# Sample attention on four column groups, and split activations at a pitch of 288 words

**Profiler page.** One profiled execution on the slowest core, in us unless ns is written; L12 is line 12 of the kernel. 1 busy time (PEld: TensorE's weight loads), 2 busy tenths in 40 slices (PEclk: granted clock), 3 DMA queues, 4 the chain that ended last, 5 costly groups with the idle time before them and its releaser, 6 DMA issues.

```text
span 1253.4 us, 25824 instructions
## 1 busy us (share of the span) xinstructions
PE 1192.2 (95%) x9113; PEld 1129.2 (90%) x9113; DVE 828.7 (66%) x1820; ACT 524.9 (42%) x821; POOL 448.3 (36%) x230
## 2 busy tenths in 40 slices
PE   7999999899699999999999999998999999999996
PEld 7997877468599999989999999998999999999995
DVE  4447716535599999984666677745666666666665
ACT  4435214413333666665444444442333333333333
POOL 2101134013266999996666666662000000000000
PEclk9998998989799999999999999998999999999998
DMA  7773666214233444444333444343555555555550
GB/s 254 247 279 120 204 214 252 84 34 160 75 134 119 168 167 163 175 161 152 136 134 134 136 140 143 134 145 136 176 182 184 178 175 183 184 179 176 181 184 35
DMA packets 54663, 201.07 MB, mean 160 GB/s; under 512 B 6208, under 2 KB 6208, under 8 KB 54240
## 3 DMA queue, kind: packets, MB, share of 16 engines
q1 hardware_dynamic: 48960, 177.30, 40.6%
q0 software_dynamic: 5376, 23.01, 5.5%
q10 hardware_dynamic: 288, 0.30, 0.1%
HBM read 197.20 MB, written 3.38 MB: 160 GB/s over the span
## 4 chain that ended last, share of the span: by engine, by line
PE 82%; issue 7%; POOL 5%; DVE 4%; ACT 2%; POOLq 0%; DMA 0%; DVEq 0%; ACTq 0%
PE psum L1641 20%; PE psum L1650 10%; PE psum L1583 8%; PE psum L1578 8%; PE psum L1579 8%; PE psum L1612 5%; PE psum L1325 5%; PE psum L1326 4%; PE psum L1329 4%; POOL w_lo L531 4%; PE psum L1486 2%; PE psum L1309 1%; PE psum L1364 1%; PE psum L1559 1%; PE psum L1538 1%
## 5 line engine op out<-in xcount | busy, mean ns | idle before, releaser
L531 POOL TENSOR_TENSOR w_lo<-ring,w_hi 128x1024 fp32r<-128x1024 f32 x128 | 336.1, 2634 | 117.1 <-ACT w_hi L749 116.2
L1578 PE MATMUL psum<-h_hi,w_hi 128*128 128x264 f32 x1024 | 261.3, 291 | 0.0
L1641 PE MATMUL psum<-cells_hi,w_hi 128*128 128x264 f32 x1024 | 256.0, 285 | 5.5 <-DVE cells_lo L1269 5.5
L1641 PE MATMUL psum<-cells_lo,w_hi 128*128 128x264 f32 x1024 | 255.9, 286 | 0.0
L1579 PE MATMUL psum<-h_lo,w_hi 128*128 128x264 f32 x1024 | 255.4, 285 | 0.0
L796 ACT ACTIVATE w_hi<-ring 128x1024 fp32r<-128x1024 f32 x128 | 135.6, 1060 | 239.6 <-PE psum L1641 239.4
L749 ACT ACTIVATE w_hi<-ring 128x1024 fp32r<-128x1024 f32 x128 | 135.6, 1060 | 171.0 <-PE psum L1579 135.8
L1641 PEld LDWEIGHTS psum<-cells_hi,w_hi 128*128 128x128 f32 x1024 | 194.1, 190 | 5.7 <-issue 5.7
L1641 PEld LDWEIGHTS psum<-cells_lo,w_hi 128*128 128x128 f32 x1024 | 193.7, 189 | 0.0
L1578 PEld LDWEIGHTS psum<-h_hi,w_hi 128*128 128x128 f32 x1024 | 193.1, 189 | 0.3 <-issue 0.2
L1579 PEld LDWEIGHTS psum<-h_lo,w_hi 128*128 128x128 f32 x1024 | 193.1, 189 | 0.0
(11 more groups left out here) (258 smaller groups left out, 1824.0 us busy)
## 6 DMA issues: line engine op xcount, KB each, us to landing
ring<-experts_u_dram SPq DMA_DIRECT2D x128, 512.0 KB, 3.2
ring<-experts_v_dram SPq DMA_DIRECT2D x128, 512.0 KB, 3.2
ring<-weights_dram SPq DMA_DIRECT2D x78, 512.0 KB, 3.6
arena<-k_cache_dram POOLq DMA_DIRECT2D x16, 576.0 KB, 6.4
arena<-v_cache_dram POOLq DMA_DIRECT2D x16, 512.0 KB, 7.7
kv_out_dram<-arena POOLq DMA_DIRECT2D x1, 2244.0 KB, 8.6
arena<-alibi_dram POOLq DMA_DIRECT2D x1, 1664.0 KB, 8.8
xt<-x_t_dram SPq DMA_DIRECT2D x2, 528.0 KB, 5.6
```

What stands on the lines that cost most here:

```text
L531: pool.tensor_tensor(halves_of(w_lo, k, D), raw, halves_of(w_hi, k, D), ALU.subtract)\
L1578: pe.matmul(out, part(hi, c, P), part(h_hi, c, T), start=(c == 0), stop=False)
L1641: last = pe.matmul(psum[:, c, 0:T], part(hi, c, P), cells[n], start=(first and n == 0), stop=False)
```

**Timings so far.**

| what | value |
|---|---|
| median of 3 runs | 1250.42 us (1249.16 to 1252.38) |
| profiled execution, its own time | 1255.38 us |
| its span in the profile | 1253.4 us |
| mean granted TensorE clock | 0.978 |
| PE busy | 1192.2 us (95%) |
| DVE / ACT / POOL busy | 828.7 / 524.9 / 448.3 us |
| chain that ended last | PE 82%, issue 7%, POOL 5%, DVE 4%, ACT 2% |

**Task.**

```python
z = u @ w_in                       # q, k, v of both attentions, indexer q/k/w, two gates
A = diff_attend(...)               # 4 heads, two softmax maps per head, minus lambda, RMS sub-norm
B = sparse_attend(...)             # 8 heads, keys that an indexer's top-64 selects
m = (sigmoid(gate_A) * (A @ w_a_up) + sigmoid(gate_B) * (B @ w_b_up)) @ w_out
h = LayerNorm(alpha * u + m)
y = LayerNorm(alpha * h + PEER(h)) # 16384 experts of one neuron, 128 of them per token

# sample tokens b = 0..7, L = 256 past keys + 1 new one
ka_all = concatenate([paged(c_da_k), ka])     # the same for values, sparse keys, indexer keys
a = diff_attend(qa, ka_all, va_all, ...)
o = sparse_attend(qs, k_sel, v_sel, ...)
```

**Patch.** Two things change. For sample tokens, each stationary operand is 32 columns wide instead of 64 and holds four tokens. In the scores, differential attention writes PSUM partitions 0 to 31, sparse attention 32 to 63 and the indexer 64 to 95, tokens 0 to 3 in one bank and 4 to 7 in another. In the values, four tokens write the four quarters of one bank, so that there are four banks (two kinds, two halves of the tokens), four picks of 128 x 512, and 16 small products behind them instead of 8. The softmax runs on two tiles of 64 x 257 as before, now one per half of the tokens. And the chunks of the split activations start 288 words apart instead of 264, with the base of the memory map at a multiple of 128 bytes instead of 32 and some regions in another order; operations that ran over all chunks at once now go by chunk or by pair.

```diff
+PITCH = 288
+ROW = (D // P) * PITCH
-        base = -(-nc.sbuf_base // 32) * 32
+        base = -(-nc.sbuf_base // 128) * 128
-        x_hi = rounded("x_hi", "ht", 0, DC * T)
+        x_hi = rounded("x_hi", "ht", 0, ROW - PITCH + T)
-        cells_hi = rounded("cells_hi", "work", 6144, 2 * T)
+        cells_hi = rounded("cells_hi", "work", 6144, 2 * PITCH)
...
+        def token_part(buf, k):
+            return buf[:, k * PITCH:k * PITCH + T]
...
-            dve.tensor_tensor(x_lo[:, :], xt[:, :], x_hi[:, :], ALU.subtract).then_inc(S["x_lo_made"], 1)
+            for k in range(0, DC, 2):
+                dve.tensor_tensor(token_pair(x_lo, k), xt[:, k * T:(k + 2) * T].rearrange("p (c t) -> p c t", c=2),
+                                  token_pair(x_hi, k), ALU.subtract).then_inc(S["x_lo_made"], 1)
...
             for n in range(2):
-                base = samp_pad[:, n, 0, 0:1]
-                dst = bass.AP(base.tensor, base.offset, [list(base.ap[0]), [512, PAGES], [72, TS], [1, 8]])
-                dve.tensor_copy(dst, bank("sampT")[:, 192 * n:192 * n + 128].rearrange("p (g b m) -> p g b m", g=PAGES, b=TS))\
-                    .then_inc(S["pad_filled"], 1)
+                for g in range(2):
+                    pages = turned[:, g, 0:128].rearrange("p (a n b m) -> p a n b m", a=PAGES, n=2, b=4)[:, :, n, :, :]
+                    dve.tensor_copy(samp_pad[:, n, :, 4 * g:4 * g + 4, 0:8], pages).then_inc(S["pad_filled"], 1)
...
-            def pick(n, name, mask, heads):
-                await_unit(dve, name)
-                drain_unit(dve.tensor_tensor(samp_rows[0:64, n, :].rearrange("p (h e) -> p h e", h=heads),
-                                             bank(name)[0:64, :].rearrange("p (h e) -> p h e", h=heads),
-                                             cst[0:64, mask:mask + heads].unsqueeze(2).to_broadcast([64, heads, 512 // heads]),
-                                             ALU.mult), name)
+            def pick(n, kind, mask, heads):
+                for g in range(2):
+                    name = f"samp_{kind}{g}"
+                    await_unit(dve, name)
+                    drain_unit(dve.tensor_tensor(samp_rows[:, n, g, :].rearrange("p (h e) -> p h e", h=heads),
+                                                 bank(name).rearrange("p (h e) -> p h e", h=heads),
+                                                 cst[:, mask:mask + heads].unsqueeze(2).to_broadcast([P, heads, 512 // heads]),
+                                                 ALU.mult), name)
...
                 for c in range(DC):
-                    pe.matmul(out, part(hi, c, P), part(x_parts[0], c, T), start=(c == 0), stop=False)
-                    pe.matmul(out, part(hi, c, P), part(x_parts[1], c, T), start=False, stop=False)
+                    pe.matmul(out, part(hi, c, P), token_part(x_parts[0], c), start=(c == 0), stop=False)
+                    pe.matmul(out, part(hi, c, P), token_part(x_parts[1], c), start=False, stop=False)
...
             for b in range(TS):
                 pe.wait_ge(S["k_ready"], b + 1)
-                buf = kbuf[b % 2]
-                for n, kind in enumerate(("diff", "sparse")):
-                    for j in range(4):
-                        last = pe.matmul(psum[0:64, 2 + n, 0:KEYS], qpad[kind][:, j, b, :], buf[:, 4 * n + j, :],
-                                         start=(b == 0 and j == 0), stop=(b == TS - 1 and j == 3 and n == 0))
-                last = pe.matmul(psum[0:64, 4, 0:KEYS], qpad["idx"][:, b, :], buf[:, 8, :],
-                                 start=(b == 0), stop=(b == TS - 1))
+                buf, scored = kbuf[b % 2], psum[:, 2 + b // 4, 0:KEYS]
+                pe.matmul(scored[64:96], qpad["idx"][:, b, :], buf[:, 8, :], start=(b % 4 == 0), stop=(b % 4 == 3))
+                for j in range(4):
+                    for n, kind in enumerate(("diff", "sparse")):
+                        last = pe.matmul(scored[32 * n:32 * n + 32], qpad[kind][:, j, b, :], buf[:, 4 * n + j, :],
+                                         start=(b % 4 == 0 and j == 0), stop=(b % 4 == 3 and j == 3 and n == 0))
                 last.then_inc(S["k_used"] if b < TS - 1 else S["sample_scored"], 1)
...
             for n, kind in enumerate(("diff", "sparse")):
-                fill(f"samp_{kind}")
-                pe.wait_ge(S["pad_filled"], n + 1)
-                for b in range(TS):
-                    pe.wait_ge(vc_loaded[b], 32)
+                pe.wait_ge(S["pad_filled"], 2 * n + 2)
+                for h in range(2):
+                    name = f"samp_{kind}{h}"
+                    fill(name)
+                    for b in range(4 * h, 4 * h + 4):
+                        pe.wait_ge(vc_loaded[b], 32)
                     for g in range(PAGES):
-                        last = pe.matmul(bank(f"samp_{kind}")[0:64, :], samp_pad[:, n, g, 64 * b:64 * (b + 1)],
-                                         vbuf[b][kind][:, g, :], start=(b == 0 and g == 0),
-                                         stop=(b == TS - 1 and g == PAGES - 1))
-                last.then_inc(S["unit_filled"], 1)
+                        for q in range(4):
+                            last = pe.matmul(bank(name)[32 * q:32 * q + 32, :], samp_pad[:, n, g, 4 * h + q, :],
+                                             vbuf[4 * h + q][kind][:, g, :], start=(g == 0), stop=(g == PAGES - 1))
+                    last.then_inc(S["unit_filled"], 1)
 
             fill("samp_o")
             for n, kind in enumerate(("diff", "sparse")):
-                await_drained(pe, f"samp_{kind}")
+                for h in range(2):
+                    await_drained(pe, f"samp_{kind}{h}")
                 for j in range(4):
-                    last = pe.matmul(bank("samp_o")[:, 32 * n + 8 * j:32 * n + 8 * (j + 1)],
-                                     samp_rows[0:64, n, j * P:(j + 1) * P], cst[0:64, C_DIAG:C_DIAG + TS],
-                                     start=True, stop=True)
+                    for h in range(2):
+                        last = pe.matmul(bank("samp_o")[:, 32 * n + 8 * j:32 * n + 8 * (j + 1)],
+                                         samp_rows[:, n, h, j * P:(j + 1) * P], cst[:, C_OWNER + TS * h:C_OWNER + TS * (h + 1)],
+                                         start=(h == 0), stop=(h == 1))
```

More of the change, by code:

```diff
@@ L72 @@
 C_HEAD = C_PAIR + 4
-CONSTS = C_HEAD + 8
+C_GROUP = C_HEAD + 8
+C_OWNER = C_GROUP + 2 * TS
+CONSTS = C_OWNER + 2 * TS
 B_SPARSE, B_CAUSAL = 4, 12
@@ L81 @@
 ROUNDS = T // TOGETHER
-SMALL = 1736
-SB_FIRST, SB_SECOND, SBIAS = 2 * KEYS, 2 * KEYS + 1, 2 * KEYS + 2
+SMALL = 1560
+SB_FIRST, SB_SECOND, SBIAS = KEYS, KEYS + 1, 512
 P_LN1G, P_LN1B, P_LN2G, P_LN2B, P_SUBLN, P_LAM, PARAMS = 0, 8, 16, 24, 32, 33, 37
@@ L96 @@
               + [f"sparseT{u}" for u in range(6)] + ["sparse_o0", "sparse_o1"]
-              + ["sampT", "rms0", "rms1", "samp_diff", "samp_sparse", "samp_o", "rms2"])
+              + ["sampT", "rms0", "rms1", "samp_diff0", "samp_diff1", "samp_sparse0", "samp_sparse1",
+                 "samp_o", "rms2"])
 UNIT = {name: n for n, name in enumerate(UNIT_ORDER)}
@@ L141, in build_program @@
         xt = region("xt", DC * T)
-        ht = region("ht", DC * T)
+        work = region("work", 8192)
+        arena = region("arena", P * T)
+        ht = region("ht", ROW - PITCH + T)
         cst = region("cst", CONSTS)
@@ L146, in build_program @@
         sbias = region("sbias", SBIAS)
-        arena = region("arena", P * T)
-        work = region("work", 8192)
         small = region("small", SMALL)
-        x_hi = rounded("x_hi", "ht", 0, DC * T)
-        x_lo = rounded("x_lo", "work", 0, DC * T)
-        z_hi = rounded("z_hi", "work", 2112, 2 * D)
-        z_lo = rounded("z_lo", "work", 4160, 2 * D)
+        x_hi = rounded("x_hi", "ht", 0, ROW - PITCH + T)
+        x_lo = rounded("x_lo", "work", 0, ROW)
+        z_hi = rounded("z_hi", "work", ROW, 2 * D)
+        z_lo = rounded("z_lo", "work", ROW + 2 * D, 2 * D)
         wq_hi = rounded("wq_hi", "arena", ARENA_FREE, 2 * D)
@@ L164, in build_program @@
         diff_lo = rounded("diff_lo", "arena", P * T - 4 * T, 4 * T)
[L165 to L168, removed]
+        merged_hi = rounded("merged_hi", "arena", MERGED_PARTS, ROW)
+        merged_lo = rounded("merged_lo", "arena", MERGED_PARTS + ROW, ROW)
+        h_hi = rounded("h_hi", "ht", 0, ROW - PITCH + T)
+        h_lo = rounded("h_lo", "work", 0, ROW)
         w_hi = rounded("w_hi", "xt", 0, 2 * D)
-        w_lo = rounded("w_lo", "work", 3648, 2 * D)
-        cells_hi = rounded("cells_hi", "work", 6144, 2 * T)
-        cells_lo = rounded("cells_lo", "work", 6144 + 2 * T, 2 * T)
+        w_lo = rounded("w_lo", "work", ROW + 1536, 2 * D)
+        cells_hi = rounded("cells_hi", "work", 6144, 2 * PITCH)
+        cells_lo = rounded("cells_lo", "work", 6144 + 2 * PITCH, 2 * PITCH)
         class Carve:
@@ L185, in build_program @@
         qpad_flat = a(2 * 2048 + 512)
```

(132 more changed lines are left out.)

44 lines of the change are left out of this document (23 added, 21 removed).

**Predicted.** The prediction took PE to bound the sample values (27.63 us), with VectorE's queue and GpSimd's key loads limiting the gain. From 1250.4 us it took 9 for the values and 2 for the scores: about 1239 us, range 1230 to 1246.

**Outcome.** The edit saved 0.71% of the run time.

| kernel | median of the runs | ratio to before, 95% interval |
|---|---|---|
| before | 1250.65 us (1249.16 to 1252.90) | |
| changed | 1244.6 us (1240.33 to 1244.89) | 0.9929 (0.9911 to 0.9946) |

A forecast was written before the change was run, and what follows sets the result against it.

The forecast's parts named there:

- 9 from the sample values: Sample value stage up to adding the tokens' outputs: outputs added at about 253 instead of 262.8 us, 9 to 10 us saved.
- 2 from the scores: Scores of the sample tokens: shrink by half, about 2 us per token, but with GpSimd's key loads 2 us in all.
- nothing from the pitch: Chunk layout of the split activations: the pitch brings nothing, since at 264 words some chunks are aligned already.
- value products of 32 columns overlap four at a time: Sample value matmuls on PE: on four column groups they shrink from 27.6 to about 8 us.
- the gain is cut short by VectorE: Second picks after the sample values: they stand behind VectorE's up-projection work, which runs until 252.2 us in the kernel before.
- its time for the last pick: VectorE after the sample values: without its 3 us wait, with two more picks of 0.7 us, last pick at about 251 us.
- the small products behind the last pick: Between the last pick and adding the tokens' outputs: some 2 us of small products, outputs added at about 253 us.

**Why the prediction was right in its sum and wrong in its terms.**

The prediction was 1239 us, 11 less than before, in a range of 1230 to 1246: 9 from the sample values, 2 from the scores, nothing from the pitch. Measured were 1244.6 us, 6 less by the medians and 9 by the ratio. The first two terms were too large, one cause of the gain was not in it at all, and these errors partly cancelled: that the sum came so near is in part luck.

**The main cause of the outcome: the sample values.** The prediction held that value products of 32 columns overlap four at a time, 8 us in all. They do overlap: four records start within 0.43 us at the upper clock, where one record of 64 columns took 0.432 us. Their 27.6 us became 10.2 us, in two pieces of 6.5 and 3.6 us, since part of the first and all of the second ran at the lower clock. With the sample values alone changed the kernel took 0.9927 of the time of before (0.9910 to 0.9944), 7 to 11 us less. The Trainium skill, "TensorE: Matmul & The Clock Gate", Part 3, has matmuls in different column groups run at the same time and gives 2.38 times for three groups of 32 columns. The trace agrees on the overlap, and here four groups gave four times the rate at the upper clock.

The prediction also held that the gain is cut short by VectorE, whose picks stand behind its work for the up-projection. That was right, and its time for the last pick was right to within half a microsecond: it put its end 17.8 us behind the start of the value products (251 us, with a start at 233.2), and the pick ended 17.5 us behind it (252.6 us, with a start at 235.1). But the path was another: the chain of the kernel after runs through the first pick, not the second ones. The value units and the picks take turns in a ring of three PSUM banks, so that the fourth of the four groups of value products has no bank until the first pick has emptied one. TensorE waited 4.9 us for that pick, then took 3.6 us for its last 16 value records and 6.9 us for the small products, without another wait.

**The term that was mis-sized there: the small products behind the last pick**, put at some 2 us. From the end of the last pick to the adding of the outputs 4.5 us passed (252.6 to 257.15). There are 32 records of small products instead of 16, 6.9 us in all, and each costs 217 ns instead of 118: the granted clock was 0.50 of 2.4 GHz in this stretch, the lower level, where before it was 1.00. Half of the records need the second picks; at 118 ns these would take 1.9 us, an estimate from the rows of before that agrees with the prediction's 2. So it was the clock that the prediction left out. Before, TensorE had been busy for 27.7 us ahead of the small products; after, it had waited 4.9 us. That the wait is what lowered the clock is read from these rows; no run removed the wait alone. So the stage gained 7.3 us instead of 9.

**The step that failed: 2 us from the scores.** The prediction saw that GpSimd loads keys one token after the other as slowly as TensorE used them, and still counted 2 us, about the shortening of one token, without saying where they would reach the end. The scores did halve, from 4.1 to 1.9 us per token at the upper clock (first the chain of before, start us, us, what; then TensorE's timeline after):

```profile
130.31 3.62 PE psum L1403 x16
133.93 0.45 PE psum L1405 x2
...
151.13 0.40 PE L1426 MATMUL psum<-arena 128*32 128x257 f32 x1
...
151.37 1.69 PE L1429 MATMUL psum<-arena 128*32 128x257 f32 x14
```

But the chain of the kernel after shows the gain gone (start us, us, what; L1354 are low products of a gate tile, L1429 scores, "issue" behind them the flight of a load):

```profile
139.24 2.13 PE psum L1354 x8
...
142.35 2.61 PE psum L1429 x14
...
148.30 8.44 issue
...
180.58 5.23 issue
...
187.27 2.60 PE psum L1429 x14
```

A gate tile waits until 139.2 us for a weight half that VectorE makes only after its selection, whatever the scores cost; so the third token's scores end only at 145.0 us, and GpSimd goes on to the load of the fifth token's keys then, before at 145.7. TensorE's spare time became 9.2 us of waits for keys, 6.8 of them before the last token, behind which the clock is low: the last token's scores took 3.6 us, and the stretch from 186 to 199 us ran at 0.63 of the clock where before had 0.87. The last record of the scores starts at 189.2 us, before at 189.3, and the values start 1.9 us later instead of 2 earlier. The size of that loss is not shown: in four traces with the scores of before the values start anywhere from 230.0 to 233.2 us, in the two with the scores of the change and its loads at 232.5 and 235.1. Neither lies ahead of that range, so that no gain is seen. Without the loads of keys the last record started at 175.9 us and the kernel took 1223.6 us: the loads are the bound.

**What was not in the prediction: GpSimd's sum of h_hi and h_lo.** With the pitch it could no longer be one flat operation and became eight. In the kernel before, VectorE's first copy for the blocks out began 0.7 us into that sum of 4.65 us and ended with it, 4.09 us for a copy whose median is 0.30; TensorE stood 5.5 us. With the sum split and nothing else changed, the copy took 0.89 us, TensorE's wait was 2.7 us, and the kernel took 0.9965 of the time of before (0.9951 to 0.9978), some 4 us less. The prediction does not mention the sum and so put it at nothing, without a reason; no engine waits for its result at that point, and it cost time all the same. The Trainium skill, "SBUF — State Buffer", section "Who interferes with whom", has VectorE in its two-port modes, which a copy or a cast can enter, share a pair of ports with GpSimd: "Whoever issues first gets the shared pair for the whole instruction; the other fully blocks (not throttle)". The trace agrees: the copy ended 0.15 us after the sum that had begun before it. The ports and the mode themselves are not seen in a trace.

**The pitch: nothing, as predicted.** With 264 words in place of 288 and the rest of the change kept, the kernel took 0.9910 of the time of before (0.9890 to 0.9929), the change 0.9929; the interval of the change is 0.9911 to 0.9946, a pair of matmuls takes 0.24 us in either layout, and the blocks out 373.3 and 373.1 us. That chunks at all four multiples of 32 bytes within 128 had shown one cost in the kernel before was enough to tell it beforehand.

With the sample values and the split sum changed together, and scores and pitch as before, the kernel took 0.9917 of the time of before (0.9903 to 0.9930), so that these two parts account for the whole outcome. How much the sum adds to the values is less sure than either: 0.9927 and 0.9917 overlap, and the 4 us are those of the run with the sum alone.

**What to carry to other kernels.**

Where small stationary operands leave columns of the array free, write neighbouring products to different column groups, and then look at who waits next: here the gain was cut short by VectorE's queue and the PSUM bank that it empties, by the loads of keys, and by a clock that was low behind TensorE's new waits. A term for work behind such a wait is priced at the lower clock too. An operation that nobody waits for can still hold up another engine, as the 4.65 us sum did; before putting a long GpSimd operation beside the first VectorE operation of a stage, cut it into pieces. Before laying data out anew for alignment, look whether the old layout already holds some aligned operands, and whether they are any faster.

**What the hardware showed that was not expected.**

Four matmul records of 128 rows by 32 columns with 512 fp32 columns, in different column groups, started within 0.43 us, the distance at which records of 64 columns had followed each other one by one, with their four weight loads in 0.12 us between them. And making TensorE's work shorter went with a lower clock behind it: after a wait of 4.9 us a small product cost 217 ns instead of 118, and after one of 6.8 us the scores of one token 3.6 us instead of 1.9. In both places the granted clock had fallen, to 0.50 and 0.63 of 2.4 GHz in the stretch, where before it was 1.00 and 0.87.
